# Hybrid attention and delta-rule layer: convolution taps and attention sums moved to VectorE, third search, table load and last grams moved in the plan

### What does this kernel compute?

```python
proj = rms_norm(x, ln_w) @ w_in            # splits: aq ak av ag iq ik iw dq dk dv dz db da
# sparse attention: an indexer score picks topk = 128 causal keys for each query
score = einsum(relu(q_idx . k_idx), w_idx); keep the 128 largest of each row
o_a = softmax(q k^T / 8, kept keys only) @ v * silu(ag)
# gated delta rule
q, k, v = silu(causal_depthwise_conv([dq, dk, dv], conv_w))     # 4 taps
q, k = l2_norm(q), l2_norm(k)
beta = sigmoid(db);  g = -exp(A_log) * softplus(da + dt_bias)   # decay, summed within a chunk
# per chunk: solve (I + strict(beta k k^T * decay)) [u w] = [beta v, beta k exp(g)]
# o = q state + lower(q k^T * decay) (u - w state); state is carried from chunk to chunk
o_d = rms_norm(o_d, dn_norm_w) * silu(dz)
out = x + concat(o_a, o_d) @ w_out
```

### What was edited?

- The last tap of each convolution tile was a scaled copy on ScalarE, followed by three multiply-adds on VectorE. Now VectorE does all four taps, the first as a scaling.
- The attention output of each query block (omix) is copied out of its bank by VectorE instead of ScalarE.
- The 16 pairs of the third search were cut in 8 parts of two, four under dk and four under dq. Now they are cut in 16 parts of one, three under each unit of dk and one under each unit of dq.
- A one-column SiLU activation (dz_table) is put behind the last decay exponential.
- The first run of three pieces gets two; mixC 0 and 1 move down, behind the last gram; five pieces instead of four follow the last gram, three of them behind the last keep.
- The transposes dV of v and their scalings vB move: chunks 0 and 1 to level 1, chunk 2 to level 3, chunk 3 to level 5.

```diff
--- before.py
+++ after.py
@@ -172,7 +172,7 @@
     for n in range(4):
         unit("dk", n)
         attend((1, 1, 2, 2)[n])
-        plan.append(("topk", 3, n, 8))
+        plan.extend([("topk", 3, 3 * n + i, 16) for i in range(3)])
     for g, before in (("dq", "dk"), ("dv", "dq"), ("ag", "dv")):
         for n in range(4):
             if (g, n) == ("ag", 3):
@@ -183,7 +183,7 @@
             if (g, n) != ("ag", 3):
                 attend(2 if n == 0 else 3)
             if g == "dq":
-                plan.append(("topk", 3, 4 + n, 8))
+                plan.append(("topk", 3, 12 + n, 16))
             if g == "ag":
                 plan.append(("dQ", n))
         if g != "ag":
@@ -207,21 +207,27 @@
     plan.extend([("dK", 1), ("dec", 1)])
     piece(2)
     plan.extend([("kk", 1), ("pack", 0, 2), ("keep", 0), ("gated", 0), ("gated", 1)])
-    piece(3)
+    piece(2)
     plan.extend([("dK", 2), ("dec", 2), ("keep", 1)])
     piece(2)
     plan.extend([("kk", 2), ("pack", 2, 3), ("gated", 2), ("gated", 3)])
     piece(2)
-    plan.extend([("dK", 3), ("dec", 3), ("keep", 2), ("mixC", 0)])
+    plan.extend([("dK", 3), ("dec", 3), ("keep", 2)])
     piece(2)
-    plan.extend([("kk", 3), ("pack", 3, 4), ("mixC", 1)])
-    piece(2)
+    plan.extend([("kk", 3), ("dz_table",), ("pack", 3, 4), ("mixC", 0)])
+    piece()
+    plan.append(("mixC", 1))
+    piece()
     plan.extend([("mixC", 2), ("mixC", 3), ("keep", 3)])
-    piece(2)
+    piece(3)
     for l in range(1, LEVELS):
         plan.append(("Z", l))
+        if l == 1:
+            plan.extend([("dV", 0), ("dV", 1), ("vB", 0), ("vB", 1)])
+        if l in (3, 5):
+            plan.extend([("dV", (l + 1) // 2), ("vB", (l + 1) // 2)])
         if 2 <= l <= 5:
-            plan.extend([("dV", l - 2), ("vB", l - 2), ("dzw", l - 2)])
+            plan.append(("dzw", l - 2))
         piece(2 if l < 3 else 1)
         plan.append(("U", l))
         piece(1)
@@ -423,6 +429,7 @@
         gc, g_last = gc2[:, 0:NT * DH], gc2[:, NT * DH:]
         e_g, e_last, diff, e_diff, b_eg = (tiny(NT * DH) for _ in range(5))
         top8 = tiny(8)
+        silu_warm = tiny(1)
         mx, nmx, p_sum = tiny(NT * AH), tiny(NT * AH), tiny(NT * AH)
         q_pos, q_neg = tiny(NT * AH), tiny(NT * AH)
         ss_k, ss_q, eps_q, ss_o, rk2, nbr, kb, bk = (tiny(NT * DH) for _ in range(8))
@@ -456,7 +463,7 @@
             sem(n) for n in ("nmx_ready", "exp_done", "r_ready", "prob_normed", "av_done"))
         q_scale_ready = sem("q_scale_ready")
         mix_hi_ready, mix_lo_ready = sem("mix_hi_ready"), sem("mix_lo_ready")
-        conv_done, conv_silu, tapped = sem("conv_done"), sem("conv_silu"), sem("tapped")
+        conv_done, conv_silu = sem("conv_done"), sem("conv_silu")
         k_squared, k_summed, q_summed = sem("k_squared"), sem("k_summed"), sem("q_summed")
         decay_ready, eps_q_ready, bk_ready = sem("decay_ready"), sem("eps_q_ready"), sem("bk_ready")
         intra_done, intra_masked, qe_done = sem("intra_done"), sem("intra_masked"), sem("qe_done")
@@ -963,13 +970,6 @@
                             if n:
                                 act.wait_ge(conv_done, 4 * (n - 1) + j + 1)
                             copy_out(key, conv_in[:, j, 3:])
-                    if name in ("dk", "dq", "dv"):
-                        n = ("dk", "dq", "dv").index(name)
-                        for j in range(4):
-                            tap = R_CONV + 12 * (TAPS - 1) + ("dq", "dk", "dv").index(name) * 4 + j
-                            wait_out(act, (name, j))
-                            nc.scalar.activation(conv_out[:, 4 * n + j, :], conv_in[:, j, 3:], ACT.Copy,
-                                                 scale=cols[:, tap:tap + 1]).then_inc(tapped, 1)
                 elif kind == "miscT":
                     copy_out(s, misc[:, :, :].rearrange("p t n -> p (t n)"), src=at_bank(s)[:, 0:NT * MISC])
                 elif kind == "gates":
@@ -1018,11 +1018,10 @@
                         if i >= 2:
                             wait_av(act, i - 2)
                         copy_out(s, probT[:, i % 2, 0:n], src=at_bank(s)[:, 0:n])
-                elif kind == "omix":
-                    qb = a[0]
-                    wait_full(act, ("O", qb))
-                    nc.scalar.activation(gate[:, 0:4, qb * P:(qb + 1) * P], heads(bank[7][:, :]), ACT.Copy).then_inc(
-                        free(("O", qb)), 1)
+                elif kind == "dz_table":
+
+                    act.wait_ge(decay_ready, NT)
+                    nc.scalar.activation(silu_warm, ones[:, 0:1], ACT.Silu)
                 elif kind == "pack":
 
                     c0, c1 = a
@@ -1280,6 +1279,11 @@
                             wait_av(dve, i - 2)
                         wait_full(dve, s)
                         nc.vector.tensor_copy(probT[:, i % 2, 0:n], at_bank(s)[:, 0:n]).then_inc(free(s), 1)
+                elif kind == "omix":
+                    qb = a[0]
+                    wait_full(dve, ("O", qb))
+                    nc.vector.tensor_copy(gate[:, :, qb * P:(qb + 1) * P], heads(bank[7][:, :])).then_inc(
+                        free(("O", qb)), 1)
                 elif kind == "gated":
 
                     j = a[0]
@@ -1294,7 +1298,7 @@
                 elif kind == "conv":
                     name, j = a
                     n = ("dk", "dq", "dv").index(name)
-                    dve.wait_ge(tapped, 4 * n + j + 1)
+                    wait_out(dve, (name, j))
                     if n == 0 and j == 0:
                         dve.wait_ge(pool_const, 3)
                     y = conv_out[:, 4 * n + j, :]
@@ -1305,9 +1309,10 @@
                         c = R_CONV + 12 * i + tile
                         return cols[:, c:c + 1]
 
-                    for i in range(TAPS - 1):
+                    link(nc.vector.tensor_scalar(y, conv_in[:, j, 0:SEQ], tap(0), None, ALU.mult))
+                    for i in range(1, TAPS):
                         ins = nc.vector.scalar_tensor_tensor(y, conv_in[:, j, i:i + SEQ], tap(i), y, ALU.mult, ALU.add)
-                        if i < TAPS - 2:
+                        if i < TAPS - 1:
                             link(ins)
                     ins.then_inc(conv_done, 1)
                 elif kind == "dQ":
```

### What does the profiler show before the change?

One profiled execution on the slowest core, in us unless ns is written; L12 is line 12 of the kernel. 1 busy time (PEld: TensorE's weight loads), 2 busy tenths in 40 slices (PEclk: granted clock), 3 DMA queues, 4 the chain that ended last, 5 costly groups with the idle time before them and its releaser, 6 DMA issues.

```text
span 414.5 us, 7947 instructions
## 1 busy us (share of the span) xinstructions
PE 391.3 (94%) x3082; PEld 306.5 (74%) x3082; DVE 244.1 (59%) x535; ACT 194.7 (47%) x376; POOL 192.5 (46%) x133
## 2 busy tenths in 40 slices
PE   8799999999989998998999999999996988999996
PEld 8589775787877776665766677788885766899875
DVE  2726233999997558676876456658784115334532
ACT  5754436625623362357642783349656314325410
POOL 3557342292585454442554566519558543202411
PEclk9999999999999998999999999999999899999999
DMA  8654212033133312111111102111111640000022
GB/s 259 208 154 113 93 51 71 32 84 120 50 104 102 101 53 60 42 52 51 51 53 51 52 2 55 47 51 52 51 51 55 225 137 5 3 2 2 25 77 102
DMA packets 17205, 30.53 MB, mean 74 GB/s; under 512 B 3416, under 2 KB 3856, under 8 KB 17168
## 3 DMA queue, kind: packets, MB, share of 16 engines
q1 hardware_dynamic: 17168, 30.02, 23.3%
HBM read 27.92 MB, written 2.10 MB: 72 GB/s over the span
## 4 chain that ended last, share of the span: by engine, by line
PE 65%; DVE 17%; issue 7%; ACT 6%; POOL 2%; DMA 1%; SPq 0%; DVEq 0%; ACTq 0%; POOLq 0%
PE bank L632 37%; PE bank L651 5%; PE bank L595 4%; PE bank L736 4%; PE bank L752 4%; DVE arena L1309 2%; DVE arena L1255 2%; PE bank L719 2%; DVE gate L1288 2%; POOL rstd L1458 2%; PE bank L851 2%; DVE arena L1235 1%; DMA arena<-in_x 1%; PE bank L831 1%; DVE small L1234 1%
## 5 line engine op out<-in xcount | busy, mean ns | idle before, releaser
L1452 POOL TENSOR_TENSOR w_lo<-w_raw,w_hi 128x1024 fp32r<-128x1024 f32 (+1 forms) x45 | 109.1, 2430 | 84.8 <-ACT w_hi L909 83.9
L914 ACT ACTIVATE arena<-bank 128x512 f32<-128x512 f32 (+5 forms) x83 | 43.0, 528 | 75.4 <-PE bank L595 17.2
L632 PE MATMUL bank<-w_hi,in_hi 128*128 128x512 f32 x160 | 66.2, 414 | 4.2 <-ACT gate L914 2.7
L632 PE MATMUL bank<-in_hi,w_hi 128*128 128x512 f32 (+2 forms) x168 | 66.4, 395 | 1.5 <-DVE in_lo L1164 1.0
L1538 POOL TENSOR_SCALAR arena<-arena,small 128x128 f32<-128x128 f32 (+3 forms) x32 | 35.1, 1102 | 64.4 <-DVE small L1293 64.2
L632 PE MATMUL bank<-in_lo,w_hi 128*128 128x512 f32 (+2 forms) x168 | 64.5, 384 | 0.1
L632 PE MATMUL bank<-in_hi,w_lo 128*128 128x512 f32 (+2 forms) x168 | 64.5, 384 | 0.0
L632 PE MATMUL bank<-w_lo,in_hi 128*128 128x512 f32 x160 | 63.2, 395 | 0.0
L632 PE MATMUL bank<-w_hi,in_lo 128*128 128x512 f32 x160 | 63.1, 394 | 0.0
L909 ACT ACTIVATE w_hi<-w_raw 128x1024 fp32r<-128x1024 f32 (+1 forms) x45 | 47.0, 1049 | 20.7 <-PE bank L632 16.5
L1012 ACT ACTIVATE arena<-arena,small 128x128 f32<-128x128 f32 (+3 forms) x32 | 20.9, 654 | 56.2 <-DVE small L1273 56.2
(11 more groups left out here) (177 smaller groups left out, 605.7 us busy)
## 6 DMA issues: line engine op xcount, KB each, us to landing
w_raw<-in_w_in SPq DMA_DIRECT2D x36, 512.0 KB, 3.6
arena<-in_x SPq DMA_DIRECT2D x8, 512.0 KB, 4.4
w_raw<-in_w_out SPq DMA_DIRECT2D x8, 512.0 KB, 3.7
out<-arena SPq DMA_DIRECT2D x8, 256.0 KB, 2.0
w_raw<-in_w_in SPq DMA_DIRECT2D x1, 288.0 KB, 6.6
consts<-constants SPq DMA_DIRECT2D x1, 144.0 KB, 3.9
gate<-constants SPq DMA_DIRECT2D x1, 80.0 KB, 6.0
dnw<-in_dn_norm_w SPq DMA_DIRECT2D x1, 64.0 KB, 5.4
```

Of the source, the lines that this page charges most:

```text
L632: ins = nc.tensor.matmul(dst, a, b, start=(k == k_tiles(name)[0] and m == 0), stop=(k == k_tiles(name)[-1] and m == 2))
L914: nc.scalar.activation(dst, at_bank(key)[:, :] if src is None else src, func, **kw).then_inc(free(key), 1)
L1452: nc.gpsimd.tensor_tensor(w_lo[:, u % SPLIT_RING, 0:n], w_raw[:, u % RAW_RING, 0:n], w_hi[:, u % SPLIT_RING, 0:n].bitcast(F32), ALU.subtra ...
```

### What were the times without the change?

| | us |
|---|---|
| median of 3 runs | 417.01 (416.94 to 418.65) |
| profiled execution, its own time | 416.23 |
| its span, first to last instruction | 414.5 |
| TensorE busy | 391.3 (94%) |
| VectorE busy | 244.1 (59%) |
| ScalarE busy | 194.7 (47%) |
| GpSimd busy | 192.5 (46%) |

### Faster or slower?

Faster: a run takes 0.54% less time than it did.

| | before | after |
|---|---|---|
| median, us (17 runs of each) | 416.94 | 414.12 |
| ratio, 95% interval | | 0.9946 (0.9923 to 0.9969) |
| span of the profiled execution, us | 414.5 | 414.7 |
| TensorE / VectorE / ScalarE busy, us | 391.3 / 244.1 / 194.7 | 391.3 / 257.2 / 185.8 |

The kernel became faster by 0.5%, 2.8 us by the medians, where 5.8 us had been forecast. The profiled execution of the changed kernel took 416.43 us, one of its longest (its lowest run is 412.43), so its span by itself says little: the five other executions with the same mean granted clock, 0.992, have spans of 411.8 to 412.4 us. Its trace shows where time is lost, and probably overstates how much; sizes are taken from medians. What happens between fixed points of the program says more.

The account below looks back on a forecast made before the run. TensorE, busy for 94% of the span, was taken as the limit, so only its idle time and lower clock could be won: 417.0 - 4.0 (hand-over from dz) - 1.8 (attention) = 411.2 us, range 407.3 to 415.8.

Parts of the forecast that it names:

- low clock: TensorE's granted clock: 0.84 after the dz hand-over, worth about 1.8 us; 0.91 under the attention, some 1.7 us.
- both places: Hand-over from dz projection to level solves, 5.4 us; attention under the dk and dq projections, 4.7 us.
- attention term: Under the dk and dq projections: TensorE idle time and low clock of 4.7 us, of which 1.8 us credited.
- price of a tap: Twelve new scalings on VectorE: 485 ns each, at most about 711 ns, so 5.8 to 8.5 us over three stages.
- feared delay through VectorE: Convolution stages: extra VectorE work holds projection banks, TensorE idles 3 us more per stage, time 420 us; slower: chance 0.08.
- tail term: Hand-over from dz projection to level solves: TensorE idle time and low clock of 5.4 us, of which 4.0 us credited.

### Why was the prediction wrong: one of its two terms was given back?

- **The direction and the bottleneck held.** TensorE was taken as the limit, so that only its idle time and its low clock could be won. It is busy for 391.3 us in both kernels, and the change made the kernel faster, 416.94 to 414.12 us (ratio 0.9946, 0.9923 to 0.9969). The forecast was 411.2 us, a gain of 5.8 us; the gain was 2.8 us. The range was to allow for both places closing fully, which by their own sizes, 5.4 and 4.7 us, is 406.9 us, a little under its lower end of 407.3.

- **The attention term held, in part by luck.** The forecast credited 1.8 us for taking twelve taps off ScalarE ahead of the softmax exponentials and moving four search steps out of the dq stage. With only the attention and convolution part changed, the kernel took 414.51 us against 417.03 us, 2.5 us less (ratio 0.9929, 0.9905 to 0.9953). The mechanism is seen in the trace of the kernel before: TensorE waits 1.63 us at 192 us and 1.00 us at 236 us for a ScalarE copy that stands behind four taps (2.55 us), and 0.54 us at 212 us for the attention output, which ScalarE copied too. All three waits were gone. But the forecast counted only 149 to 168 and 188 to 204 us. There the idle time fell from 1.6 to 0.15 us in the second and grew from 1.4 to 1.9 us in the first, 1.0 us in sum; the rest came from the two waits at 212 and 236 us, which it did not list. The low clock in 149 to 168 us (0.91) did not go.

- **The price of a tap was right for nine of twelve.** A new scaling of 128x512 on VectorE was put at 485 to 711 ns. Nine took 477 to 744 ns; three took 2.1 to 2.3 us while GpSimd ran its subtraction of the weights beside them. The sum was 12.0 us, where at most 8.5 us had been expected. VectorE had room: it rose from 59% to 62% of the span. The feared delay through VectorE came once, as the 0.5 us more of waiting in 149 to 168 us, for a copy that stands behind a convolution with its new tap.

- **The failed step is the tail term, 4.0 us credited at the hand-over from dz to the level solves.** The local part of it came true: TensorE's wait for the evacuation of dz fell from 2.67 to 0.74 us, and the low clock behind it went. With only the moves behind the projection TensorE came to level 2 of the solve 3.5 us earlier than before. Yet this kernel took 418.09 us against 417.03 us (ratio 1.0016, 0.9990 to 1.0042), so at the end the term is worth nothing that can be told from zero. The forecast took idle time removed from TensorE as time removed from the end, and did not ask what the earlier TensorE would meet next.

- **The main cause of the missing gain: TensorE arrived early at code that had not been fetched.** In the middle of level 2 it needs a new block of instructions. In the changed kernel a load of output weights and the second load of x fill the DMA engines from 320.5 to 326 us (103% and 99% busy in the two stretches of 2 us from 322 on). TensorE enters the block ahead at 320.80, the packet with the next one starts only 4.01 us later, and TensorE stands still for 3.40 us until 327.15; then its clock is 0.52 over 328 to 331 us, after 1.00 before the gap. Before the change it came to the same place late, held up by the wait for dz and the low clock behind it; the packet started 0.97 us after the block ahead was entered, and the wait was 0.35 us. With the load of x cut to an eighth (the residual sum of the other columns is left out), the packet started after 1.72 us, the gap fell to 1.17 us, the clock stayed at 1.00 through 320 to 331 us, and the changed kernel took 411.65 us (ratio 0.9870, 0.9840 to 0.9899). The same cut left the kernel before at 416.65 us (0.9996, 0.9973 to 1.0020). So the load costs the old order nothing and the new one some 2.5 to 3 us, nearly the whole of the missing 3.0 us.

- **The clock was judged rightly in kind.** The forecast tied the 0.84 in 320 to 331 us to the idle time ahead of it. Over the same stretch the changed kernel shows 0.84 again, this time behind the new gap, and 1.00 when that gap is 1.17 us. The forecast expected the low clock to go with the wait for dz; it moved with the idle time.

- **A part is left even without the load.** With the load of x cut in both, the changed kernel leads by 5.0 us, of which the attention part is 2.5 us; about 2.5 us remain for a tail credited with 4.0 us. TensorE still waits for code there, 4.6 us in sum in levels 1 to 6, against 3.6 us in the kernel before with the same cut. Every one of these waits ends 1.2 to 1.5 us after a packet of code, as in all traces of this case. What fewer or larger products in the levels would give back was not tested, nor what each move of the tail is worth by itself.

### What carries over to other kernels?

When a wait on the limiting engine is removed, look at what that engine will now reach too soon; here it was 10 us further on. A gap called issue in the middle of a run of many tiny instructions is a sign that code, not data, is late: look for a packet of the instruction queue just ahead of the gap's end, and at the data queue in the same stretch. A large load that nobody needs yet is better kept away from such places, but moving it can delay another block: with the whole load issued later the gap in level 2 fell to 1.22 us, one of 3.43 us opened in level 4, and the time, 412.94 us (ratio 0.9890, 0.9843 to 0.9936), could not be told from that of the changed kernel. A part of a change that saves 2 us of waiting in its own stretch can be worth nothing at the end, so time it alone. And a mean over a group can hide two sorts: look at its spread before using it as a price.

### What did the runs show of the hardware?

- In levels 1 to 6 all 40 gaps called issue, in seven traces, end 1.2 to 1.5 us after the end of a packet of code, which itself takes 0.9 to 1.5 us. For the gap of level 2 the packet started 0.97 to 0.99 us after TensorE entered the block ahead in the old order, 1.7 and 1.9 us after it in the new order without the whole second load of x beside it, and 4.0 us after it with that load. Even undisturbed, at least 3.4 us passed from the entry of one block to the first instruction of the next: from 341.79 to 345.17 in the kernel before, where the block's own work filled 2.9 us and the wait was 0.46 us.
- A level's 128 products of 32x32 run in about 1.3 us when their code is there. Three kernels showed a gap of 3.40 to 3.43 us in such a run when the data queue was full ahead of it; in the middle of level 2 the gap was 1.17 to 1.22 us in the new order when it was not, and 0.35 to 0.40 us in the old order.
- The scaling of 128x512 from SBUF to SBUF on VectorE took 477 to 744 ns nine times, and 2.1 to 2.3 us the three times when GpSimd's 128x1024 subtraction ran beside it for 1.8 to 2.0 us. That the subtraction is the reason was not tested by itself.
